# Moving two elementwise steps of a chunked delta-rule block to GpSimd, and spreading its solve over four quarters of TensorE

## The edit

GpSimd instead of VectorE multiplies the reads by the decay (slot 1 of `LA`), at the end of its head of a block; the gram waits for it by a signal of its own. GpSimd instead of VectorE adds the identity to the masked gram, in eight pieces of 64x128 in place of four of 64x256, ahead of its copies of the masked gram into `LA`. The odd pairs' two heads are exchanged in `AI`, and so in the inverse and the right-hand side: each of the four pairings of input half and output half of TensorE is now used in the solve, whose result goes to two banks. ScalarE takes that result of the first chunk ahead of the low-rank exponentials in place of between them, and the second solve waits for the first chunk's output to be read.

```diff
@@ tensor
                     for p in range(NP):
                         for e in range(2):
-                            last = nc.tensor.matmul(bank[5][half(e), p * HD:(p + 1) * HD], LA[e][:, p, j, 0], SV[e][:, p],
+                            last = nc.tensor.matmul(bank[5][half(e ^ p % 2), p * HD:(p + 1) * HD], LA[e][:, p, j, 0], SV[e][:, p],
                                                     start=True, stop=True)
                 def solve(j):
                     s.wait(r_ready, j + 1)
+                    if j:
+                        s.wait(y_ready, j)
                     let_through(pe, pe_gate)
-                    for p in range(NP):
-                        for e in range(2):
-                            h = half(e)
-                            last = nc.tensor.matmul(bank[5][h, 256 + p * HD:256 + (p + 1) * HD], LX[h, p // 2, j, p % 2, 0], R[h, p], start=True, stop=True)
+                    for a in range(2):
+                        for r, c in QUARTERS:
+                            x = r ^ c
+                            last = nc.tensor.matmul(step_banks[1][half(c), x, 256 + a * HD:256 + (a + 1) * HD], LX[half(r), a, j, x, 0],
+                                                    R[half(r), 2 * a + x], start=True, stop=True)
                     last.then_inc(u_ps.sem, 1)
...
                     s.wait(lhs_ready, 1)
+                    s.wait(read_ready, 1)
                     for j in range(NC):
@@ scalar
+                def update_of(e):
+                    return step_banks[1][half(e), :, 256:256 + 2 * HD].rearrange("p x (a t) -> p x a t", a=2)
+
                 def take_u(j):
                     s.wait(u_ps, j + 1)
-                    s(nc.scalar.activation(UV[j][0][half(0), :, :].rearrange(flat), bank[5][half(0), 256:512], ACT.Copy), act_half, hold=False)
-                    s(nc.scalar.activation(UV[j][1][half(1), :, :].rearrange(flat), bank[5][half(1), 256:512], ACT.Copy), u_ready)
+                    s(nc.scalar.activation(UV[j][0][half(0), :, :].rearrange("p (a x) t -> p a x t", x=2), update_of(0), ACT.Copy), act_half, hold=False)
+                    s(nc.scalar.activation(UV[j][1][half(1), :, :].rearrange("p (a x) t -> p a x t", x=2), update_of(1), ACT.Copy), u_ready)
...
+                    take_u(0)
                     if ahead:
                         exp_low_rank(0)
-                    take_u(0)
-                    if ahead:
                         exp_low_rank(1)
@@ gpsimd
-                def head(n):
+                def head(n, first=False):
...
+                    if not first:
+                        s.wait(y_ps, NC)
+                    hd.wait(exps_ready, 2)
+                    for e in range(2):
+                        h = half(e)
+                        hd(nc.gpsimd.tensor_tensor(LA[e][h, :, :, 1], chunks(mix[h, 0:4]), chunks(sig[h, 0]), ALU.mult),
+                           read_ready if e else head_pool)
                     hd.end("pool head")
                 def run(n, first, ahead, par):
                     s.block(n)
                     s.wait(mix_ready, 4)
                     s(copy(prev[:, :, 0:1], prev[:, :, T2:T2 + 1], ones[:, 0:MIX].unsqueeze(2)), carry_ready)
+                    for j in range(NC):
+                        for e in range(2):
+                            s.wait(sm_ready, 2 * j + e + 1)
+                            h = half(e)
+                            for x in range(2):
+                                s(nc.gpsimd.tensor_tensor(AI[half(e ^ x), :, j, x, 0], SM[j][e][h, :, 0].rearrange("q (a x) t -> q a x t", a=2)[:, :, x],
+                                                          ident64[h, :].unsqueeze(1).broadcast_to([HD, 2, HD]), ALU.add),
+                                  ai_ready if e and j and x else pool_own)
                     if not first:
                         pv.block(n - 1)
                         pv.wait(y2_ready, 1)
@@ vector
                 def first_factor():
+                    s.wait(ai_ready, 1)
                     for a in range(2):
...
-                    s.wait(exps_ready, 2)
-                    for e in range(2):
-                        h = half(e)
-                        s(nc.vector.tensor_tensor(LA[e][h, :, :, 1], chunks(mix[h, 0:4]), chunks(sig[h, 0]), ALU.mult), hold=False)
...
-                        for e in range(2):
-                            h = half(e)
-                            s(nc.vector.tensor_tensor(AI[h, :, j, :, 0], SM[j][e][h, :, 0].rearrange("q (a p) t -> q a p t", a=2),
-                                                      ident64[h, :].unsqueeze(1).unsqueeze(1).broadcast_to([HD, 2, 2, HD]), ALU.add),
-                              hold=bool(e and j))
                     first_factor()
```

More of the change, by code:

```diff
@@ L62 @@
 HEAD_DVE = 9
-DVE_OWN = 14
+DVE_OWN = 8
 LN_MAX = 1e19
@@ L787, in second_pass @@
             head_dve = signal("head_dve", HEAD_DVE)
-            head_pool = signal("head_pool", 1)
+            head_pool = signal("head_pool", 2)
+            read_ready = signal("read_ready", 1)
+            ai_ready = signal("ai_ready", 1)
             dve_own = signal("dve2_own", DVE_OWN)
-            pool_own = signal("pool2_own", NC)
+            pool_own = signal("pool2_own", NC + 7)
             act_own = signal("act2_own", 1)
@@ L1255, in take_step @@
                         s(nc.scalar.activation(to, of, ACT.Copy), lx_ready, hold=False)
+                def update_of(e):
+                    return step_banks[1][half(e), :, 256:256 + 2 * HD].rearrange("p x (a t) -> p x a t", a=2)
                 def take_u(j):
                     s.wait(u_ps, j + 1)
-                    s(nc.scalar.activation(UV[j][0][half(0), :, :].rearrange(flat), bank[5][half(0), 256:512], ACT.Copy), act_half, hold=False)
-                    s(nc.scalar.activation(UV[j][1][half(1), :, :].rearrange(flat), bank[5][half(1), 256:512], ACT.Copy), u_ready)
+                    s(nc.scalar.activation(UV[j][0][half(0), :, :].rearrange("p (a x) t -> p x a t", x=2), update_of(0), ACT.Copy), act_half, hold=False)
+                    s(nc.scalar.activation(UV[j][1][half(1), :, :].rearrange("p (a x) t -> p x a t", x=2), update_of(1), ACT.Copy), u_ready)
                 def second_values(to):
@@ L1387, in run @@
                         for e in range(2):
-                            s.wait(sm_ready, 2 * j + e + 1)
                             o = half(1 - e)
@@ L1418, in gpsimd @@
                 pool.wait_ge(zero_ready, 1)
-                head(0)
+                head(0, True)
                 each_block(pool, run)
```

## The program it belongs to

```python
# all (B,S,H,N) float32; H = 8 heads, N = 64, S = 4096, B = 1
def step(state, inp):
    r_t, w_t, k_t, v_t, a_t, b_t = inp
    sa = jnp.einsum('bhij,bhj->bhi', state, a_t)
    state = (state * w_t[:, :, None, :]
             + sa[..., :, None] * b_t[..., None, :]
             + v_t[..., :, None] * k_t[..., None, :])
    y = jnp.einsum('bhij,bhj->bhi', state, r_t)
    return state, y
y = wkv7_scan(r_h, decay, k_h, v_h, -kk, kk * a_h)
```

## Baseline

| | |
|---|---|
| median of three runs | 2629.35 us (2628.88 to 2630.71) |
| the profiled execution, its own time | 2628.31 us |
| its span | 2626.6 us |
| granted TensorE clock, mean | 0.988 |
| TensorE busy (matmul) | 2547.5 us, 97% |
| VectorE busy | 1520.5 us, 58% |
| ScalarE busy | 1163.3 us, 44% |
| GpSimd busy | 484.0 us, 18% |
| mask of the gram, VectorE (line 1587), one of four in a block | 0.69 us |
| gram plus identity, VectorE (line 1592), one of four in a block | 0.42 us |
| TensorE in the block from 1500.00 to 1557.42 us | 56.84 us busy of 57.42, clock 1.00 |

### One profiled run, no edit

One profiled execution on the slowest core, in us unless ns is written; L12 is line 12 of the kernel. 1 busy time (PEld: TensorE's weight loads), 2 busy tenths in 40 slices (PEclk: granted clock), 3 DMA queues, 4 the chain that ended last, 5 costly groups with the idle time before them and its releaser, 6 DMA issues.

```text
span 2626.6 us, 74898 instructions
## 1 busy us (share of the span) xinstructions
PE 2547.5 (97%) x30741; PEld 2102.5 (80%) x30741; DVE 1520.5 (58%) x3199; ACT 1163.3 (44%) x2626; POOL 484.0 (18%) x622
## 2 busy tenths in 40 slices
PE   6999999999999999999999999999999999999995
PEld 6777777777778888888888888888888888888883
DVE  2412121212157677777767777776677777667774
ACT  3324242323225455544445554454455445445542
POOL 3210101010121112211211121121112112111210
PEclk8999999999999999999999999999999999999997
DMA  8632322323210001000000101000010100001000
GB/s 338 255 112 81 110 93 99 102 90 112 81 65 10 26 29 39 26 34 26 26 26 26 42 26 34 26 26 26 26 42 26 34 26 26 26 26 42 26 18 25
DMA packets 68706, 153.08 MB, mean 58 GB/s; under 512 B 3977, under 2 KB 37342, under 8 KB 66398
## 3 DMA queue, kind: packets, MB, share of 16 engines
q1 hardware_dynamic: 63134, 130.08, 14.1%
q0 software_dynamic: 1680, 11.01, 1.0%
q10 hardware_dynamic: 3632, 7.87, 0.8%
HBM read 98.61 MB, written 50.33 MB: 57 GB/s over the span
## 4 chain that ended last, share of the span: by engine, by line
PE 74%; DVE 16%; ACT 4%; issue 3%; DMA 1%; DVEq 0%; SPq 0%; ACTq 0%
PE banks L949 20%; PE banks L355 16%; PE banks L984 9%; PE banks L387 8%; PE banks L932 7%; PE banks L1004 6%; DVE SM L1587 2%; DVE LA L1570 2%; DVE LA L1576 2%; PE banks L960 1%; PE banks L1112 1%; DVE t L1467 1%; DVE mix L1438 1%; DVE kk L1474 1%; DVE stmp L1519 1%
## 5 line engine op out<-in xcount | busy, mean ns | idle before, releaser
L949 PE MATMUL banks<-xT,w 128*128 128x128 f32 x5232 | 634.0, 279 | 0.0
L949 PEld LDWEIGHTS banks<-xT,w 128*128 128x128 f32 x5232 | 598.3, 192 | 31.1 <-issue 27.1
L1255 ACT ACTIVATE LX<-banks 128x512 f32<-128x512 f32 (+1 forms) x384 | 184.9, 524 | 642.6 <-DVE WT L1532 436.5
L355 PE MATMUL banks<-xT,w 128*128 128x256 f32 x2048 | 448.3, 381 | 4.8 <-ACT xT L475 4.8
L355 PEld LDWEIGHTS banks<-xT,w 128*128 128x128 f32 x2048 | 391.3, 191 | 65.3 <-issue 10.5
L932 PE MATMUL banks<-xT,w 128*64 128x128 f32 x6944 | 420.1, 274 | 0.0
L932 PEld LDWEIGHTS banks<-xT,w 128*64 128x64 f32 x6944 | 380.3, 137 | 6.3
L984 PE MATMUL banks<-wo,Y 128*128 128x512 f32 x512 | 234.3, 601 | 4.7 <-DVE Y L1492 4.7
L387 PE MATMUL banks<-wo,yc 128*128 128x512 f32 x512 | 224.8, 592 | 0.0
L672 DVE TENSOR_SCALAR gate<-gate 128x1024 f32<-128x1024 f32 x16 | 11.1, 694 | 367.7 <-ACT gate L495 367.7
L1532 DVE TENSOR_TENSOR WT<-banks,level_mask 128x256 f32<-128x256 f32 x256 | 102.6, 422 | 187.7 <-PE banks L1004 179.7
(11 more groups left out here) (185 smaller groups left out, 3587.6 us busy)
## 6 DMA issues: line engine op xcount, KB each, us to landing
x_in<-in_x SPq DMA_DIRECT2D x16, 1024.0 KB, 7.4
xr<-in_x SPq DMA_DIRECT2D x32, 512.0 KB, 4.3
xt_dram<-xT SPq DMA_DIRECT2D x32, 512.0 KB, 8.6
h_dram<-xr SPq DMA_DIRECT2D x32, 512.0 KB, 2.6
xT<-xt_dram SPq DMA_DIRECT2D x32, 512.0 KB, 3.3
gate_row<-h_dram SPq DMA_DIRECT2D x32, 512.0 KB, 4.3
out<-gate_row SPq DMA_DIRECT2D x32, 512.0 KB, 2.6
w<-in_w_in POOLq DMA_DIRECT2D x8, 1088.0 KB, 10.9
```

Of the source, the lines that this page charges most:

```text
L355: last = nc.tensor.matmul(bank[t // 2][:, (t % 2) * T1:(t % 2 + 1) * T1], w1[:, k, t * P:(t + 1) * P], xT[:, k, :], start=(k == 0), stop=( ...
L949: last = (by_halves if halves else nc.tensor.matmul)(bank[b][:, q * P:(q + 1) * P], w2[:, k, (t0 + q) * P:(t0 + q + 1) * P], xT[par][:, k, :],
L1255: s(nc.scalar.activation(to, of, ACT.Copy), lx_ready, hold=False)
```

## A guess before measuring

The prediction took TensorE to bound the second pass. It summed 0.4 us (solve) and 0.3 us (gram), nothing for the identity, to 0.7 us a block, about 20 us: 2609 us, range 2599 to 2623.

## Timing with the edit

The edit cost 0.52% of the run time.

The changed kernel takes 2642.72 us, the median of five runs (2640.3 to 2644.34), against 2628.99 us for the kernel before: 1.0052 of its time, 95% interval 1.0041 to 1.0063. That is 13.7 us slower. The forecast was 2609 us, with a range of 2599 to 2623.

A forecast was written before the change was run, and what follows sets the result against it.

The forecast's parts named there:

- The gram no longer waits for VectorE: Ahead of the gram in the second pass: TensorE's wait for LA, up to 0.4 us, goes; 0.3 us a block.
- The identity comes in time and costs nothing: Mask plus identity: eight GpSimd pieces, 4.2 us, masks about 0.8 us earlier, first factor just in time; nothing counted.
- The solve is shorter: Both solves of a block: each from 0.61 to about 0.31 us; 0.4 us a block counted of 0.6 us.
- The way to the other side: Eight GpSimd pieces take 7 us, first factor over 2 us late, kernel near 2665 us; slower by over 0.2%: chance 0.12.

## Afterwards

### Why the prediction was wrong

**The main cause.** The kernel became 13.7 us slower because both elementwise steps given to GpSimd cost the path that leads to TensorE more than they freed: while GpSimd reads its operands VectorE is held up, and the eight identity pieces, one behind the other, end later than VectorE's four sums did. The reads cost 12.7 us and the identity 18.3 us when each is put alone into the kernel before, and the one real gain, the solve, is worth 9.0 us alone. Put in one behind the other, each state against the kernel before timed with it, the solve makes the kernel 9.0 us faster, the solve and the identity together 5.2 us slower, and all three 13.7 us slower. There the identity costs 14.2 us and the reads 8.5 us, so the two losses overlap in part; how was not pursued.

**The gram no longer waits for VectorE: wrong, and this is the step that failed first.** The prediction took 1.41 us off VectorE's way to the gram counted 0.3 us a block as won, and asked of GpSimd only whether its result would come in time. It did come in time. But VectorE's instructions with both inputs in SBUF that started while GpSimd read its operands stood still until it was through: a 128x512 product took 1.64 us instead of 0.69 us, and a pair of 64x512 products 2.27 us instead of 1.40 us. VectorE lost 1.82 us for 1.41 us saved, and TensorE's wait for `LA` went from 9.4 to 18.2 us. With the reads alone on GpSimd the kernel took 2641.52 us, 12.7 us or 0.4 us a block more than before. With the reads put back on VectorE and the rest of the change kept it took 2634.06 us. With memsets in their place, which keep GpSimd busy and write the same tile but read nothing, both instructions were back at 0.69 and 1.41 us and the kernel took 2591.13 us. The Trainium skill states it in SBUF — State Buffer, Who interferes with whom: a VectorE instruction with two SBUF inputs contends with a GpSimd instruction that reads SBUF, not with one that only writes, and the loser blocks until the other is done. The trace agrees: each held instruction ended 0.53 us after GpSimd's read ended, and the run with memsets shows the other half of it.

The kernel before had shown it already. Its `kk<-kk,rn` took 0.85 us, while `rk<-mix,k`, of the same 128x512 shape, took 0.69 us; it started at 1516.12 while GpSimd's last `BK` piece ran until 1516.43, and ended at 1516.97, 0.54 us later. A plainer sign stood earlier in the block: the clamp `sig<-sig`, a TENSOR_SCALAR with a single input tensor, took 1.27 us beside GpSimd's `rn` and 0.43 us where GpSimd was idle. The prediction read GpSimd's rows for their length and never laid them beside VectorE's.

**The identity comes in time and costs nothing: wrong in when it starts, right in how long it takes, in part by luck.** The prediction had eight pieces of 0.53 us, 4.2 us in all; they took 4.32 us (1530.39 to 1534.71). But it made up a piece of half a larger copy, 0.36 us, and a gap of 0.16 us, and measured are 0.45 us and a mean gap of 0.10 us: two misses that cancel. That the pieces would be ready some 0.5 us later after the first mask's start was right (5.18 us to the next step on VectorE in place of 4.71 us). The step that failed is that the masks would start 0.8 us earlier and make up for it. They did not: the first mask starts 1.68 us after the gram, as before (1.69 us), since VectorE was no earlier against the gram. The first step of the inverse then starts 8.13 us after the gram in place of 7.66 us in this block, 8.25 us in place of 7.95 us in the next, and TensorE's wait for the first factor rose from 4.5 us to 15.7 us between 900 and 2500 us. The identity alone on GpSimd gives 16.1 us of that wait and 2647.12 us. In the run with memsets VectorE is early and its masks start as soon as the gram allows, 1.22 us after its start: 0.47 us sooner, not 0.8 us, and just enough. The same eight pieces then cost TensorE nothing: this step of the sum hung on the one before it.

**The solve is shorter: right in direction, a little too large in size.** The prediction expected 0.31 us for 16 matmuls over four quarters, half of what 32 take; they took 0.39 us, so each solve gives TensorE 0.22 us in place of 0.30 us. It counted 0.4 us a block, 0.3 us for the first solve and 0.1 us for the second, whose result waits for ScalarE. With the solve changed alone a block took 57.08 us in place of 57.42 us, 0.34 us less, and the kernel 9.0 us less. Of the 0.44 us that both solves give, some 0.1 us a block went into a longer wait for `LA` (13.4 us in 28 waits in place of 9.4 us in 27); which of the two solves lost it was not measured. The Trainium skill says in TensorEngine Tiling (Array Packing), Key Properties, that different tiles can load weights and multiply in parallel; the trace agrees, 0.61 us to 0.39 us for the same 16 matmuls.

**The way to the other side.** The prediction named a large fixed part of a GpSimd piece, which would bring the first factor over 2 us late and the kernel to 2665 us; by its own 2 us in each of 32 blocks, on top of its 2609 us, it would have been 2673 us or more. That was not it: a piece of 64x128 took 0.45 us where one of 64x256 takes 0.72 us. It had no term at all for GpSimd slowing VectorE.

### What to carry to other kernels

Before moving an elementwise step from VectorE to GpSimd, lay the two engines' timelines side by side where the step will run: here each VectorE instruction that had both inputs in SBUF, was 0.69 us long and started while GpSimd read SBUF ended only about half a microsecond after GpSimd's, and the loss exceeded the work moved (1.82 us for 1.41 us). A clamp with one input tensor was held as well, 1.27 us for 0.43 us. No run here put the reads beside VectorE work that is not held, so whether they can be a gain elsewhere in the block is open. A VectorE instruction that takes longer than another of its shape is the sign that this is going on already. And when one gain in a sum rests on another, as the identity did here on an earlier VectorE, say so in the range: they fail together.

### What the runs showed of the hardware

- The hold goes both ways, turn by turn. GpSimd's product of 64x512 took 1.28 us where it ran without being held (the second `BK` piece, from 1520.54 us in the changed kernel). The two reads, of the same shape, took 1.52 and 1.62 us: each started while a held-up VectorE instruction was at work, and ended 1.14 and 1.16 us after that one's end (1522.37 and 1524.04 us).
- VectorE's masks, which read one operand from PSUM and one from SBUF, stayed at about 0.7 us each beside GpSimd's identity pieces.
- GpSimd's memsets of 64x512 took 0.52 us each beside VectorE products with two SBUF inputs, and those stayed at 0.69 to 0.70 us.
- Removing a short wait ahead of a group of matmuls gave more than the wait. The 32 matmuls of the gram took 2.03 to 2.06 us from first start to last end either way, but without a wait they started 0.19 us before the group ahead of them had ended, so 1.84 us were left of them on the chain.
